# Choosing the first tile of experts in three parts, with half of the first group's query chunks inside the first slots

### What does this kernel compute?

```python
q = (xb @ wq).reshape(-1, 8, 2, 128)                 # 8 heads, two halves: 16 query chunks
s = einsum('thpd,hpnd->thpn', q, keys)               # 128 scores per chunk
sv, si = top_k(s, 16)
cand = sv[:, :, 0, :, None] + sv[:, :, 1, None, :]   # 256 candidates per head
top_s, pos = top_k(cand, 16)
eidx = take_along_axis(cidx, pos)                    # 8 x 16 = 128 experts per token
w = softmax(top_s)
act = gelu(einsum('td,thkd->thk', xb, u[eidx])) * w
out = einsum('thk,thkd->td', act, v[eidx])
```

### What does the change do?

Tile 0 is chosen in parts of heads 0 and 1, 2 and 3, and 4 to 7. The first part runs before slot 0 and needs four query chunks; the second is laid into slots 0 to 14, the third into slots 18 to 44. Of group 0's 16 query chunks, eight stay before slot 0 and eight go into slots 0 to 16, two slots each; so that the expert sums can use their own PSUM banks at the same time, group 0's projections and scores take other banks. Group 1's attention starts at slot 22 instead of 0. What is counted from it moves by 22 slots: group 1's attention ends at slot 122 instead of 100, group 1's dense work at 325 instead of 303, group 2's at 729 instead of 707. Tile 1 is chosen from an offset of 46 instead of 26, tile 3 of 76 instead of 54 and tile 6 of 96 instead of 74 slots into the tile before it, each still up to 118. The load of tile 0's `xn` is issued before the query chunks, and its scaling comes ahead of the softmax's sum.

```diff
+    def due(self, x):
+        t = self.query + x
+        return t if self.g or t < 0 else t // 2
...
-START = -900
+START = -349
+PARTS = ((0, 2), (2, 4), (4, 8))
+PART_AT = (START, 0, 18)
-FOX0, FOX1 = FoxPlan(0, START, 10, 2), FoxPlan(1, 0, 8, 2)
+FOX0, FOX1 = FoxPlan(0, START, 10, 2), FoxPlan(1, 22, 8, 2)
 PLAN0, PLAN1 = Plan(0, START + 20, 10, 8, 20, 5, 4), Plan(1, FOX1.end, 4, 3, 12, 3, 3)
...
+CHOOSE1 = 46
 CHOOSE = {3: PLAN1.end - 249, 6: PLANS[2].end - 633}
...
-    first = CHOOSE.get(t, 26 if t == 1 else 20)
+    first = CHOOSE.get(t, CHOOSE1 if t == 1 else 20)
...
+        asked = [banks[0][2:4], pb[0:2], pb[0:2]]
+        scored = [pb[0:2], pb[2:4], pb[2:4]]
...
-                yield plan.at(0) - 6
+                yield plan.at(0) - (2 if g == 1 else 6)
...
-                        yield plan.query + plan.query_step * c + kk // 2
+                        yield plan.due(plan.query_step * c + kk // 2)
...
-                    last = pe.matmul(banks[g][c % 2][:, 0:n], wst[k % 3][:, kk * P:(kk + 1) * P], ...)
+                    last = pe.matmul(asked[g][c % 2][:, 0:n], wst[k % 3][:, kk * P:(kk + 1) * P], ...)
...
         def step_of(t, half):
-            return lambda at: choose_at(t, at) if t else (START, 1)[half] + half * (at - 14) * 18 // 104
+            return lambda at: choose_at(t, at) if t else PART_AT[half] + (0, 14, 26)[half] * (at - 14) // 104
...
-            h0, h1 = (4 * half, 4 * half + 4) if t == 0 else (0, HEADS)
+            h0, h1 = PARTS[half] if t == 0 else (0, HEADS)
...
             for at in range(START, 0):
                 for x in first:
                     x.to(at)
-            Pace(choose_sp(sp, 0, 0)).to(EXPERTS)
-            trunk = [Pace(fox_sp(sp, FOX1)), ...
+                if at == PLAN0.query:
+                    Pace(choose_sp(sp, 0, 0)).to(EXPERTS)
+            trunk = first + [Pace(fox_sp(sp, FOX1)), ...
...
-                    if c == 0 and t < 8 or c == 64 and t == 0:
-                        pool.wait_ge(idx_ok, after(part_of(t, c // 64) + 1))
+                    if c == 0 and t < 8 or c in (32, 64) and t == 0:
+                        pool.wait_ge(idx_ok, after(part_of(t, c // 32) + 1))
...
-            Pace(choose_act(act, 0, 0)).to(0)
+                if at == -2:
+                    Pace(choose_act(act, 0, 0)).to(0)
...
-            Pace(choose_dve(dve, ch, 0, 0)).to(0)
             dve.wait_ge(zeroed, after(1))
-            dve.wait_ge(s_stored[0], after(16 * 8))
-            dve.wait_ge(s_stored[1], after(16 * 8))
...
             dve.wait_ge(lf_ok, after(1))
-            trunk = [Pace(choose_dve(dve, ch, 0, 0, 1)), ...
+            Pace(choose_dve(dve, ch, 0, 0)).to(0)
+            trunk = [Pace(choose_dve(dve, ch, 0, 0, 1)), Pace(choose_dve(dve, ch, 0, 0, 2)), ...
```

More of the change, by code:

```diff
@@ L1520, in trunk_sp @@
                 if c + 3 < 16:
-                    yield from query_weights(c + 3, plan.query + plan.query_step * (c + 1))
+                    yield from query_weights(c + 3, plan.due(plan.query_step * (c + 1)))
                 elif g < 2:
-                    yield from weights(sp, BASES[g + 1] + c - 13, io["w_fox"][rows(c - 13), :], KD * P, plan.query + plan.query_step * (c + 1))
-                yield plan.query + plan.query_step * c + 10
+                    yield from weights(sp, BASES[g + 1] + c - 13, io["w_fox"][rows(c - 13), :], KD * P, plan.due(plan.query_step * (c + 1)))
+                yield plan.due(plan.query_step * c + 10)
                 sp.wait_ge(s_ok, after(16 * g + c + 1))
@@ L1619, in scores @@
                 k, block = (FIRST[g] + 41 + c, KD) if c < 15 else (FIRST[g] + 55, KD + 1)
-                yield plan.query + plan.query_step * c + 6
+                yield plan.due(plan.query_step * c + 6)
                 pe.wait_ge(q_ok, after(16 * g + c + 1))
@@ L1624, in scores @@
                 for j, t, nj in plan.tiles:
-                    last = pe.matmul(banks[g][2 + c % 2][0:nj, j * P:(j + 1) * P], qT[c % 2][:, j * P:j * P + nj], wst[k % 3][:, block * P:(block + 1) * P],
+                    last = pe.matmul(scored[g][c % 2][0:nj, j * P:(j + 1) * P], qT[c % 2][:, j * P:j * P + nj], wst[k % 3][:, block * P:(block + 1) * P],
                                      start=True, stop=True)
@@ L1639, in rest_pe @@
                             pe.wait_ge(q_ok, after(16 * g + c - 1))
-                    last = pe.matmul(banks[g][c % 2][:, 0:n], wst[k % 3][:, kk * P:(kk + 1) * P], xnT[g][:, kk, 0:n], start=(kk == 0), stop=(kk == KD - 1))
+                    last = pe.matmul(asked[g][c % 2][:, 0:n], wst[k % 3][:, kk * P:(kk + 1) * P], xnT[g][:, kk, 0:n], start=(kk == 0), stop=(kk == KD - 1))
                 last.then_inc(q_ps, 1)
@@ L1707, in s_copy @@
             def s_copy(c):
-                yield plan.query + plan.query_step * c + 8
+                yield plan.due(plan.query_step * c + 8)
                 act.wait_ge(s_ps, after(16 * g + c + 1))
@@ L1714, in s_copy @@
                 if first:
-                    act.activation(s[:, c, :], banks[g][2 + c % 2][:, 0:P], ACT.Copy).then_inc(s_part, 1)
+                    act.activation(s[:, c, :], scored[g][c % 2][:, 0:P], ACT.Copy).then_inc(s_part, 1)
                 if plan.full < GW:
-                    act.activation(s_ev[c % 2][0:NS, 2 * P:GW], banks[g][2 + c % 2][0:NS, 2 * P:GW], ACT.Copy).then_inc(s_part, 1)
-                act.activation(s_ev[c % 2][:, first:plan.full], banks[g][2 + c % 2][:, first:plan.full], ACT.Copy).then_inc(s_ok, 1)
+                    act.activation(s_ev[c % 2][0:NS, 2 * P:GW], scored[g][c % 2][0:NS, 2 * P:GW], ACT.Copy).then_inc(s_part, 1)
+                act.activation(s_ev[c % 2][:, first:plan.full], scored[g][c % 2][:, first:plan.full], ACT.Copy).then_inc(s_ok, 1)
             for c in range(16):
-                yield plan.query + plan.query_step * c + 5
+                yield plan.due(plan.query_step * c + 5)
                 act.wait_ge(q_ps, after(16 * g + c + 1))
                 act.wait_ge(s_ps, after(16 * g + max(c - 1, 0)))
-                act.activation(qT[c % 2][:, 0:n], banks[g][c % 2][:, 0:n], ACT.Copy).then_inc(q_ok, 1)
+                act.activation(qT[c % 2][:, 0:n], asked[g][c % 2][:, 0:n], ACT.Copy).then_inc(q_ok, 1)
                 if c:
@@ L1851, in choose_sp @@
                     sp.wait_ge(s_stored[half], after(16 * s_stored_by(g, 16)))
-                sp.wait_ge(idx_ok, after(t + 1))
+                sp.wait_ge(idx_ok, after(t + 2))
                 sp.dma_start(s[:, :, :].rearrange("p c k -> p (c k)"), io["s_scratch"][t * P:(t + 1) * P, :]).then_inc(s_loaded, 16)
@@ L1874, in part_of @@
         def part_of(t, half):
-            return half if t == 0 else t + 1
+            return half if t == 0 else t + 2
         def step_of(t, half):
-            return lambda at: choose_at(t, at) if t else (START, 1)[half] + half * (at - 14) * 18 // 104
+            return lambda at: choose_at(t, at) if t else PART_AT[half] + (0, 14, 26)[half] * (at - 14) // 104
         def choose_dve(dve, ch, t, u, half=0):
             step, part = step_of(t, half), part_of(t, half)
-            h0, h1 = (4 * half, 4 * half + 4) if t == 0 else (0, HEADS)
+            h0, h1 = PARTS[half] if t == 0 else (0, HEADS)
             yield step(14)
@@ L1932, in choose_dve @@
             dve.tensor_tensor(wv, tops, top[:, h0:h1, 0:1].broadcast_to([P, h1 - h0, TOPK]), ALU.subtract).then_inc(wd_ok, 1)
+            if half == 0:
+                dve.wait_ge(xnb_loaded[u], 16 * (t // 2 + 1))
+                if t < 8:
+                    ch(dve.scalar_tensor_tensor(xn[:, u, :], xn[:, u, :], stat[:, t, 1:2], gain2[:, :], ALU.mult, ALU.mult))
             yield step(113)
@@ L1939, in choose_dve @@
             dve.tensor_tensor(wv, wv, wsum[:, h0:h1, :].broadcast_to([P, h1 - h0, TOPK]), ALU.mult).then_inc(w_ok, 1)
[L1940 to L1943, removed]
             if t == 8:
@@ L1952, in choose_act @@
             part = part_of(t, half)
-            cols = slice(64 * half, 64 * half + 64) if t == 0 else slice(0, EXPERTS)
+            cols = slice(TOPK * PARTS[half][0], TOPK * PARTS[half][1]) if t == 0 else slice(0, EXPERTS)
             yield step_of(t, half)(110)
@@ L2195, in _ @@
                     x.to(at)
-            Pace(choose_sp(sp, 0, 0)).to(EXPERTS)
-            trunk = [Pace(fox_sp(sp, FOX1)), Pace(trunk_sp(sp, PLANS[1])), Pace(sample_sp(sp)), Pace(fox_sp(sp, FOX2)), Pace(trunk_sp(sp, PLANS[2]))]
+                if at == PLAN0.query:
+                    Pace(choose_sp(sp, 0, 0)).to(EXPERTS)
+            trunk = first + [Pace(fox_sp(sp, FOX1)), Pace(trunk_sp(sp, PLANS[1])), Pace(sample_sp(sp)), Pace(fox_sp(sp, FOX2)), Pace(trunk_sp(sp, PLANS[2]))]
             ends = []
@@ L2244, in _ @@
                     x.to(at)
-            trunk = [Pace(fox_project(pe, FOX1)), Pace(fox_pe(pe, FOX1)), Pace(units_pe(pe, PLANS[1])), Pace(rest_pe(pe, PLANS[1])), Pace(sample_pe(pe)), Pace(sample_values(pe)),
```

(13 more changed lines are left out.)

### What did one profiled run look like?

How to read it: one execution, slowest core, us unless ns; L and a number is a source line. 1 busy time by engine, 2 the same in 40 slices (tenths; PEclk the granted TensorE clock), 3 DMA queues, 4 the chain that set the end, 5 groups by cost and what they waited for, 6 DMA issues and landing times.

```text
span 4292.7 us, 52597 instructions
## 1 busy us (share of the span) xinstructions
PE 3536.7 (82%) x18525; PEld 2674.0 (62%) x18525; DVE 2722.5 (63%) x5720; ACT 2294.4 (53%) x4226; POOL 1407.1 (33%) x1160
## 2 busy tenths in 40 slices
PE   8999999996878999795888787898978667667666
PEld 6777676765666668563555666676856555555555
DVE  4677345136899766535764798697544957757744
ACT  4232211025675565755555667456665676666665
POOL 0000000002434333434453344233433445546554
PEclk9999899998989999896788889899988576666666
DMA  2110313348999999999999999999999999999997
GB/s 94 50 36 16 108 69 99 106 121 314 377 397 385 385 395 399 420 397 395 360 368 391 383 405 412 378 402 379 419 402 398 411 416 421 421 421 421 421 418 308
DMA packets 285828, 1386.28 MB, mean 323 GB/s; under 512 B 35287, under 2 KB 92311, under 8 KB 145269
## 3 DMA queue, kind: packets, MB, share of 16 engines
q0 software_dynamic: 158720, 1143.02, 65.7%
q1 hardware_dynamic: 126845, 239.90, 15.7%
HBM read 1353.41 MB, written 29.75 MB: 322 GB/s over the span
## 4 chain that ended last, share of the span: by engine, by line
PE 40%; DMA 25%; DVE 12%; ACT 7%; issue 4%; POOL 1%; SPq 1%; ACTq 0%; DVEq 0%; POOLq 0%
DMA p_ring<-in_peer_uv,p_idx 14%; PE psum L1561 9%; PE psum L2254 9%; DMA group<-in_peer_uv,p_idx 5%; PE psum L1640 4%; DVE p_ring L2332 4%; PE psum L1565 4%; DMA t_w<-in_w_merge 2%; PE psum L1606 2%; DMA t_w<-in_w_query 2%; ACT p_ring L2298 2%; PE psum L2116 2%; PE psum L1154 1%; PE psum L2086 1%; DVE group L2332 1%
## 5 line engine op out<-in xcount | busy, mean ns | idle before, releaser
L2235 POOL DMA_INDIRECT p_ring<-in_peer_uv,p_idx x806 | 982.4, 1219 | 1359.5 <-PE psum L2254 1249.1
L2332 DVE CUSTOM_DVE_ANT_0 p_ring<-p_ring,p_xn 128x1024 f32<-128x1024 f32 x806 | 980.7, 1219 | 524.6 <-DMA p_ring<-in_peer_uv,p_idx 510.5
L2254 PE MATMUL psum<-ident,p_ring 128*128 128x128 f32 x5944 | 1007.5, 327 | 350.0 <-ACT p_ring L2298 349.2
L2254 PEld LDWEIGHTS psum<-ident,p_ring 128*128 128x128 f32 x5944 | 843.2, 170 | 546.6 <-ACT p_ring L2298 459.5
L2298 ACT ACTIVATE p_ring<-p_ring,p_act_w 128x1024 f32<-128x1024 f32 x743 | 853.7, 1149 | 24.4
L2292 ACT ACTIVATE p_gl<-p_hid 128x1 f32<-128x1 f32 x1088 | 217.4, 200 | 984.2 <-DVE p_hid L2332 981.5
L2235 POOL DMA_INDIRECT group<-in_peer_uv,p_idx x282 | 354.7, 1258 | 1009.0 <-DVE p_idx L1930 517.0
L2254 PE MATMUL psum<-ident,group 128*128 128x128 f32 x2112 | 375.1, 337 | 157.4 <-ACT group L2298 157.0
L1561 PE MATMUL psum<-group,t_w 128*128 128x384 f32 (+1 forms) x1344 | 450.4, 479 | 30.3 <-DMA t_w<-in_w_merge 30.3
L2332 DVE CUSTOM_DVE_ANT_0 group<-group,p_xn 128x1024 f32<-128x1024 f32 x282 | 343.1, 1219 | 182.8 <-DMA group<-in_peer_uv,p_idx 182.6
L2254 PEld LDWEIGHTS psum<-ident,group 128*128 128x128 f32 x2112 | 310.9, 175 | 228.4 <-ACT group L2298 205.1
(11 more groups left out here) (342 smaller groups left out, 4581.4 us busy)
## 6 DMA issues: line engine op xcount, KB each, us to landing
t_w<-in_w_merge SPq DMA_DIRECT2D x72, 768.0 KB, 8.3
t_w<-in_w_query SPq DMA_DIRECT2D x45, 576.0 KB, 8.4
group<-in_cache_kT SPq DMA_DIRECT2D x64, 256.0 KB, 11.4
group<-in_cache_v SPq DMA_DIRECT2D x64, 256.0 KB
p_ring<-in_peer_uv,p_idx POOLq DMA_INDIRECT x806, 11.9
t_w<-in_w_conv SPq DMA_DIRECT2D x24, 512.0 KB, 7.3
t_w<-in_w_outs SPq DMA_DIRECT2D x24, 512.0 KB, 7.9
t_w<-in_w_fox SPq DMA_DIRECT2D x24, 512.0 KB, 24.6
```

Source lines behind the costliest of these rows:

```text
L2235: pool.indirect_dma_start(row[g], None, io["peer_uv"], bass.IndirectOffsetOnAxis(ap=idx[:, u, c:c + 1], axis=0)).then_inc(row_loaded[g], 16)
L2254: last = pe.matmul(acc[u][:, k * P:(k + 1) * P], row[given[at][0]][:, D + k * P:D + (k + 1) * P], ident[:, :], start=(c == 0 and k % 4 == ...
L2332: dve.tensor_tensor_reduce(out=row[g][:, 0:D], in0=row[g][:, 0:D], in1=xn[:, u, :], scale=1.0, scalar=0.0, op0=ALU.mult, op1=ALU.add, accu ...
```

### What were the times without the change?

| | |
|---|---|
| time, median of three | 4293.4 us |
| the profiled execution's own span | 4292.7 us |
| busy: TensorE, VectorE, ScalarE, GpSimd | 82%, 63%, 53%, 33% |
| gathered rows (software queue) | 1143 MB of 1386 MB |
| DMA busy share, 920 to 960 us | 0.43 |
| DMA busy share, 980 to 1000 us | 0.71 |
| DMA busy share, 1100 to 1300 us | 1.00 |
| TensorE and VectorE busy, 1100 to 1300 us | 152.8 and 186.0 of 200 us |
| TensorE and VectorE busy, 1300 to 1500 us | 193.2 and 171.5 of 200 us |
| DMA busy share, 3300 to 4200 us | 1.01 |

### Did it help?

Change in run time: +0.65%.

After the change the kernel takes 4318.9 us (median of four runs, 4314.5 to 4320.5) against 4292.4 us, a ratio of 1.0065 with a 95% interval of 1.0053 to 1.0077: about 26 us lost. The profiled execution spans 4316.9 us instead of 4292.7 us.

The account below looks back on a forecast made before the run. Nothing hides the query chunks and first choice before slot 0; from there gathers fill the DMA engines, and VectorE limits tile 6's slots. 4293 - 8 + 27 gave 4312, taken as 4308 with room for a denser start; range 4270 to 4330.

Parts of the forecast that it names:

- tile 6's choice: Slots 736 to 758: 22 slots hold what 44 held, 98 us of VectorE work where the gathers need 55.
- Its price: Net cost of pressing the choice of tile 6 into 22 slots: plus 27 us.
- Some 15 of the 43 us: In slots 736 to 758, rows already loaded hide some 15 of the 43 us.
- The step that failed for the start: Slots 0 to 22: the second group starts at about 1037 instead of 995 us, 42 later.
- the price of a row on TensorE: Slots 0 to 16: eight transposes per row take 1.71 us, with 2.9 for query chunks making 4.6 a slot.
- a slip in the sum: Start: first dot at about 940 us, 4.6 a slot for slots 0 to 16, so slot 17 at about 1022.
- The step that failed for the dense work: Beside the second group: denser VectorE work costs plus 5 us.
- The gain in the tail: Tail: 22 slots fewer, each 1.05 MB at 421 GB/s, 2.5 us: minus 55 us.
- the net 8 us without the squeeze: Whole kernel before the cost of tile 6: 42 later, minus 55, plus 5, net minus 8 us.

### Why was the prediction right in its direction and size, and where it was wrong?

Forecast were 4308 us, within 4270 to 4330, and "slower" as the likeliest, with a chance of 0.45; measured were 4318.9 us against 4292.4 us. (A slot is one gathered expert row per token of a tile; there are 1088, and the dense work is laid into them. The choice of a tile is VectorE's work that finds its experts, and it must be done before the tile's own slots.)

**The main cause, as forecast: tile 6's choice no longer fits beside the gathers.** It lost 33 us, against a net gain of 8.7 us from all the rest of the change. The change moves the end of the last group's dense work from slot 707 to 729. The choice of tile 6 waits for it, but must still be ready before tile 6's own slots, so its 44 slots become 22. VectorE then has some 71 us of choice and 27 us of dots in a stretch in which the gathers need 55 us. The forecast took 98 us for those 22 slots; measured were 96.6 us, against 63.3 us before the change. Putting only this shorter choice into the kernel before cost 34 us (4324.0 us); leaving half of its work out of the changed kernel brought back 35 us (4281.5 us). In those slots the DMA engines moved 295 GB/s, against 402 before the change.

**Its price was put too low.** Some 15 of the 43 us above the gathers' 55 were thought to be hidden by rows already loaded, leaving 27 (28 by its own figures); no row gave these 15. It was 33, and next to nothing of it is caught up later: the changed kernel is 25.9 us behind at slot 758 and 24.4 at the last, since behind the choice the gathers run at the same 421 GB/s as in the kernel before. The loaded rows hid only a part: the gathers kept 422 GB/s for the first 29.5 us of the stretch, then fell to 276 and 199, and came to 299 in the 18 us behind it. Counted against 421 GB/s, what was not moved there is worth some 34 us (an estimate from these windows) of the 41 by which the slots exceeded the gathers' 55.5. And the kernel before had itself taken 63 us, not 55, in these slots.

**The step that failed for the start: the price of a row on TensorE.** The forecast let the second group start 42 us later, by 4.6 us for each of the 17 slots that share TensorE with the late query chunks. Measured by the dots it starts 18 us later, and by TensorE's first product for it 25 us (1011.96 instead of 986.84 us). The row's eight transposes were priced at 1.71 us from one row of the kernel before, at 1069.31 us, where the granted clock was 0.50 (1069 to 1071 us); the rows before and after it, at 1060.62 and 1073.45 us, took 1.09 in the timeline, which has 1.91 for that one. In the shared slots the granted clock is 1.00. TensorE's timeline there, after the change:

```profile
991.05 1.04 PE L2265 MATMUL psum<-ident,p_ring 128*128 128x128 f32 x8
991.92 2.75 PE L1650 MATMUL psum<-group,t_w 128*128 128x384 f32 x8
994.50 0.83 PE L1635 MATMUL psum<-t_w,t_tmp 128*128 128x128 f32 x6
995.17 1.04 PE L2265 MATMUL psum<-ident,p_ring 128*128 128x128 f32 x8
```

Half a query chunk begins 0.87 us after its row, not 1.71: a factor of 1.97, close to that between TensorE's two levels, 2.4 and 1.2 GHz. A slot without scores takes 3.45 us there, one with scores 4.12; from the row at 947.31 to that of slot 15 at 1002.75 us it is 3.96 on average, so the price makes about 11 us of the miss. Another 4 us were a slip in the sum: 17 slots at 4.6 us from the first dot, forecast at 940, end at 1018 and not at 1022. And the dots run ahead of TensorE by the row buffers (slot 17's dot ran at 993.9 us, its transposes at 1005.17), so that the slots' times were not yet TensorE's.

**The step that failed for the dense work.** The forecast allowed 5 us for denser VectorE work beside the second group. It became 29 us, and the runs explain it in part. The expert sums that VectorE takes over from slot 20 on, no longer clear of the choice of tile 0, cost 10 us (starting them at slot 42 gave 4309.7 us). The choice of tile 1, in 72 slots instead of 92, stands beside an attention stage in which VectorE is 96% busy. Put alone into the kernel before, it cost 16.6 us, but by the trace about half of that is one wait for tile 1's scores which the changed kernel does not have; some 11 us go with VectorE's work. With half of that choice's work left out of the changed kernel 21 us came back, which is an upper bound. How the remaining 19 us divide stays open: the choice of tile 2 now begins with a wait of 8.94 us for its scores, 1.09 before, and no run tested what that costs. The shorter choice of tile 3, also suspected, cost nothing when put alone into the kernel before (4288.7 us against 4290.2 us).

**The gain in the tail** was put at 55 us for 22 slots fewer and is 55.7 by the rate of the slots behind it. Start and dense work were sized wrongly in opposite directions, 42 + 5 against 18 + 29, the same 47 us, so the net 8 us without the squeeze came out as forecast by luck, by cancellation: the changed kernel with half of tile 6's choice left out is about 8 us faster than the one before.

Over the whole span VectorE is 63% busy both before and after; only stretch by stretch does one see that it sets the time in two of them. The Trainium skill, "Perfetto Trace Analysis", section "Identifying the Most-Contended Engine", takes VectorE's occupancy for a fair measure of how close it is to its limit, and its section "Optimization Strategy" says that the most contended engine can change over time within a kernel. The trace agrees: 89.2 of 96.7 us busy in the slots of tile 6's choice, at 0.78 of the DMA engines.

### What carries over to other kernels?

When work is moved by a number of slots, look for everything that is tied to its end and has a fixed deadline: it isn't moved but pressed. Where its engine becomes the limit, it costs that engine's work in the slots that are left, less what these slots took before (96.6 less 63.3 us for tile 6); where the engine keeps room, as VectorE did in tile 3's choice (138.5 of 170.7 us busy), it cost nothing here. Set each engine's work in those slots against the limiting one's time; an engine that is 63% busy on average can still be the limit there. Price a matmul from rows at the clock that the stretch in question will have, and from more than one. And when a part of a change is tried alone in the kernel before, look in the trace whether what it lost there is also lost in the changed kernel: of the 20.8 us that tile 1's shorter choice lost alone, 10 came from a wait that the changed kernel does not have.

### What did the runs show of the hardware?

The gathers' rate in the tail is the same in every kernel here, 420 to 421 GB/s from 3520 to 4180 us, and a stretch in which they are held back (295 GB/s for 97 us) is followed by the same 421, not more. The Trainium skill, "DMA: Bandwidth & Descriptors", section "Bandwidth", measured 425 GB/s for a 16 MB load by one core with the other core of its pair idle. The trace agrees with it: 421 GB/s from gathers of 1.05 MB each.

A row of eight transposes took 0.87 us of TensorE while it was 91% busy (27.40 of 30 us from 985 to 1015 us, granted clock 1.00, the level of 2.4 GHz). One row of the kernel before took 1.71 us, at 1069.31 us: the granted clock was 0.50 there, the level of 1.2 GHz, after TensorE had stood idle for 3.81 us up to 1065.52 us. The late query chunks are not what it takes for the higher level: from 1005 to 1024 us, without them, TensorE of the kernel before was busy throughout at a granted clock of 1.00.
